# A product-key expert layer: the first group's gates ahead of the late query jobs, two query tiles in gather places, and the residual and norm with tokens on partitions

### What does this kernel compute?

```python
def peer_ffn(x, wq, sub_keys, u_tab, v_tab):
    '''PEER: y = sum_heads sum_{e in top16} softmax(score)_e * v_e * gelu(u_e . x).'''
    ...
        qv = (xi @ wq).reshape(B, PEER_BLOCK, PEER_HEADS, 2, half)
...
    x = _layer_norm(DN_ALPHA * x + peer_ffn(x, peer_wq, peer_keys, peer_u, peer_v), ln2_g, ln2_b)
```

### Which lines change?

In SP's and POOL's lists: tiles 3 and 4 go into two gather places (number 11, the last of `uv_rows`, and number 12, `spare`) at the very start, without a wait; tiles 6, 7 and 5 follow, each when the ring slot's old jobs are over. Gather 9 now waits for eight jobs and gather 10 for ten. The wait for the keys moves from the head of PE's list into `scores`. `FIRST` is 9, so seven jobs are in the loop. On ACT `exp(0)` comes right behind `query_out(6)` and `scores_out(2)`. The last head's groups are 4, 4, 2, 2, 2, 1, 1. The residual is added with tokens on partitions, straight from PSUM (`combine`, DVE); ACT's `accum_out` gives the row sums and the squares; then the rows are normalised, turned by PE, and leave PSUM with gain and shift in one instruction per 128 columns, half of them on ACT and half on DVE. A small Sqrt ahead of the last `totals` brings the table in. The third tile for the next stage waits for `combined`, as it goes into the slot of `xtok`.

```diff
-    FIRST = 10
+    FIRST = 9
...
-        for i, n in enumerate((4, 4, 4, 4) if g + 1 < U else (4, 4, 4, 2, 1, 1)):
+        for i, n in enumerate((4, 4, 4, 4) if g + 1 < U else (4, 4, 2, 2, 2, 1, 1)):
...
+        query = {n: query_tile(C, n) for n in range(PH)}
+        query[3], query[4] = places[NS - 2], places[NS - 1]
...
-                for n in range(TS, JOBS // 2):
-                    sp.wait_ge(S["job"], 2 * (n - TS) + 2)
-                    sp.dma_start(query_tile(C, n), A["peer_wq"][l_ * 8 + n, :, :]).then_inc(S[f"loaded{n % TS}"], 16)
+                for n in (3, 4, 6, 7, 5):
+                    if n >= 5:
+                        sp.wait_ge(S["job"], 2 * (n % WQ_AHEAD) + 2)
+                    sp.dma_start(query[n], A["peer_wq"][l_ * 8 + n, :, :]).then_inc(S[f"loaded{n}"], 16)
                 sp.wait_ge(S["dots"], ROWS)
                 for n in range(MIX_AHEAD):
+                    if n == 2:
+                        sp.wait_ge(S["combined"], 2 * TT)
...
+                    if j in (NS - 4, NS - 3):
+                        pool.wait_ge(S["job"], 8 if j == NS - 4 else 10)
                     if j == FEWER:
                         pool.wait_ge(S["job"], JOBS)
...
                 def scores(h):
                     pe.wait_ge(S["q_out"], 2 * h + 2)
+                    pe.wait_ge(S["keys"], 16)
...
-                pe.wait_ge(S["keys"], 16)
                 for j in range(FIRST):
                     job(j)
...
+                        if t and k == 4:
+                            pe.wait_ge(S["normed_a"], 1)
+                        elif k % 4 == 0:
+                            pe.wait_ge(S["normed"], 2 * t + k // 4 + 1)
...
-                    if q == 0:
-                        scores(4)
+                    if q in (1, 3, 5, 7):
+                        scores(4 + q // 2)
                     if FIRST + q < JOBS:
                         job(FIRST + q)
...
+                def totals(t):
+                    for c in range(2):
+                        act.wait_ge(S["combined"], 2 * t + c + 1)
+                        part = y[:, t, c * 512:(c + 1) * 512]
+                        act.activation(part, part, ACT.Copy, accum_out=total[:, t, c:c + 1]).then_inc(S["total"], 1)
+
+                def squares(t):
+                    act.wait_ge(S["mean"], t + 1)
+                    act.activation(uv[:, 0, 0:D] if t else xtok[:, 0, :], y[:, t, :], ACT.Square, bias=mean[:, t:t + 1],
+                                   accum_out=spread[:, t:t + 1]).then_inc(S["squares"], 1)
...
-                for j in range(FIRST):
-                    query(j)
+                for j in range(FIRST - 1):
+                    query_out(j)
                     if j in (1, 3):
                         rows_out(j // 2)
                         scores_out(j // 2)
-                    if j in (6, 8):
-                        scores_out(j // 2 - 1)
...
-                exp(0)
+                    if j == 6:
+                        scores_out(2)
+                        exp(0)
...
+                def combine(t):
+                    dve.wait_ge(S["sums"], (t + 1) * PH * TOPK)
+                    for c in range(2):
+                        cols = slice(c * 512, (c + 1) * 512)
+                        dve.scalar_tensor_tensor(out=y[:, t, cols], in0=xtok[:, t, cols], scalar=DN_ALPHA,
+                                                 in1=C.bank[2 * t + c][:, :], op0=ALU.mult, op1=ALU.add)\
+                           .then_inc(S["combined"], 1)
```

More of the change, by code:

```diff
@@ L3106, in turn_back @@
                     for k in range(KT):
[L3107 to L3109 removed]
+                        if t and k == 4:
+                            pe.wait_ge(S["normed_a"], 1)
+                        elif k % 4 == 0:
+                            pe.wait_ge(S["normed"], 2 * t + k // 4 + 1)
+                        ins = pe.transpose(C.bank[4 + 2 * t + k // 4][:, (k % 4) * P:(k % 4) * P + P],
                                            y[:, t, k * P:(k + 1) * P], C.sq["ident"])
[L3111 removed]
+                        if k % 4 == 3:
                             ins.then_inc(S["y_turned"], 1)
[L3114 to L3125, removed]
                 for q, (g, i, j0, size) in enumerate(groups):
@@ L3164, in exp, with query_out @@
                        .then_inc(S["exp"], 1)
-                def y_out(t):
-                    act.wait_ge(S["sums"], (t + 1) * PH * TOPK)
-                    for c in range(2):
-                        act.activation(y[:, t, c * 512:(c + 1) * 512], C.bank[2 * t + c][:, :], ACT.Copy)\
-                           .then_inc(S["y"], 1)
-                def query(j):
+                def query_out(j):
                     act.wait_ge(S["job"], j + 1)
@@ L3223, in _ @@
                     ins.then_inc(S["diag"], 1)
-                    if q and FIRST + q - 1 < JOBS:
-                        query(FIRST + q - 1)
-                    if q in (1, 3, 5, 7):
-                        scores_out(4 + q // 2)
+                    if FIRST - 1 + q < JOBS:
+                        query_out(FIRST - 1 + q)
+                    if q in (0, 2, 4, 6, 8):
+                        scores_out(3 + q // 2)
                     if i == PARTS - 1 and g + 1 < U:
                         exp(g + 1)
-                    if q == PH * PARTS + 1:
-                        y_out(0)
-                    if q == PH * PARTS + 10:
-                        mean_out(0)
-                    if q == PH * PARTS + 14:
+                    if q == PH * PARTS + 6:
+                        totals(0)
+                    if q == PH * PARTS + 9:
                         squares(0)
-                    if q == PH * PARTS + 18:
                         root(0)
-                    if q == PH * PARTS + 22:
-                        shift(0)
-                y_out(1)
-                mean_out(1)
+                    if q == PH * PARTS + 16:
+                        for k in range(0, 4):
+                            out(k, 0)
+                act.activation(total[:, 0, 0:1], total[:, 0, 0:1], ACT.Sqrt, scale=0.0, bias=C.eps[3])\
+                   .then_inc(S["table"], 1)
+                totals(1)
                 squares(1)
                 root(1)
-                shift(1)
+                act.wait_ge(S["inverse_root"], 2)
+                act.wait_ge(S["shift"], 2)
+                act.activation(y[:, 1, 512:D], y[:, 1, 512:D], ACT.Identity, scale=spread[:, 1:2], bias=shift[:, 1:2])\
+                   .then_inc(S["normed_a"], 1)
+                for k in range(0, 4):
+                    out(k, 1)
             @block.vector
@@ L3371, in _ @@
                     if q == PH * PARTS + 5:
-                        update(0)
+                        combine(0)
+                    if q == PH * PARTS + 8:
+                        centre(0)
                     if q == PH * PARTS + 12:
-                        centre(0)
-                    if q == PH * PARTS + 20:
-                        scaled(0)
-                update(1)
+                        scaled(0, 2)
+                    if q == PH * PARTS + 16:
+                        for k in range(4, KT):
+                            out(k, 0)
+                combine(1)
                 centre(1)
-                scaled(1)
+                scaled(1, 1)
+                for k in range(4, KT):
+                    out(k, 1)
         S.close()
```

86 lines of the change are left out of this document (32 added, 54 removed).

### What did one profiled run look like?

The page is one execution under the profiler, slowest core; times in us unless marked ns, Lnnn a source line. Parts: engine busy times, 40 slices in busy tenths (PEclk is TensorE's granted clock), DMA queues, the critical chain, the costliest instruction groups (busy, mean ns, idle before and its releaser), DMA issues. The chain is left out here.

```text
span 3141.6 us, 43733 instructions
## 1 busy us (share of the span) xinstructions
PE 2677.4 (85%) x17100; PEld 1887.6 (60%) x17100; DVE 1989.9 (63%) x4148; ACT 1177.5 (37%) x2228; POOL 664.2 (21%) x570
## 2 busy tenths in 40 slices
PE   7998888879999799978877778769997897777876
PEld 4895778768888689865433333338996643333333
DVE  3555665548999556545766777645644566777764
ACT  3233545338888445422222222234452222222222
POOL 0001000000005000003444444510000254445441
PEclk8998999989999999989998999989998999999998
DMA  6541000229999433419999999974342899999996
GB/s 263 229 173 45 2 3 3 115 109 352 371 377 372 153 136 110 173 68 377 392 421 422 421 421 421 421 280 140 117 161 81 341 393 422 421 421 421 422 421 280
DMA packets 120812, 838.25 MB, mean 267 GB/s; under 512 B 15382, under 2 KB 18232, under 8 KB 19480
## 3 DMA queue, kind: packets, MB, share of 16 engines
q0 software_dynamic: 77600, 564.43, 43.8%
q1 hardware_dynamic: 43000, 270.95, 22.8%
HBM read 834.02 MB, written 1.05 MB: 266 GB/s over the span
## 5 line engine op out<-in xcount | busy, mean ns | idle before, releaser
L3133 PE MATMUL bank<-uv_rows,peer_diag 128*128 128x512 f32 x1600 | 776.6, 639 | 217.5 <-ACT peer_diag L3221 217.5
L3133 PEld LDWEIGHTS bank<-uv_rows,peer_diag 128*128 128x128 f32 x1600 | 318.8, 204 | 658.5 <-issue 373.7
L3361 DVE CUSTOM_DVE_ANT_0 uv_rows<-uv_rows,ring 128x1024 f32<-128x1024 f32 x400 | 480.4, 1222 | 213.9 <-DMA uv_rows<-in_peer_uv,peer_index 212.2
L3060 POOL DMA_INDIRECT uv_rows<-in_peer_uv,peer_index x400 | 466.7, 1167 | 603.9 <-PE bank L3133 507.7
L1814 DVE TENSOR_TENSOR moe_halves<-ring,moe_halves 128x1024 fp32r<-128x1024 f32 x240 | 285.6, 1222 | 29.6 <-ACT moe_halves L1751 27.3
L3215 ACT ACTIVATE peer_gelu<-peer_act 128x4 f32<-128x4 f32 (+1 forms) x132 | 27.0, 205 | 658.3 <-DVE peer_act L3361 658.3
L1751 ACT ACTIVATE moe_halves<-ring 128x1024 fp32r<-128x1024 f32 x240 | 248.9, 1059 | 42.0 <-PE bank L155 41.9
L3221 ACT ACTIVATE peer_diag<-square,peer_wts 128x128 f32<-128x128 f32 x512 | 164.0, 390 | 259.4 <-DVE peer_wts L3368 241.7
L153 PE MATMUL bank<-x_halves,x_weights 128*128 128x256 f32 x800 | 234.9, 294 | 28.9 <-DVE x_weights L2599 26.4
L2599 DVE TENSOR_TENSOR x_weights<-ring,x_weights 128x1024 fp32r<-128x1024 f32 x116 | 140.7, 1224 | 159.7 <-ACT x_weights L2439 159.2
L154 PE MATMUL bank<-x_halves,x_weights 128*128 128x256 f32 x800 | 227.8, 285 | 0.0
(11 more groups left out here) (597 smaller groups left out, 5225.5 us busy)
## 6 DMA issues: line engine op xcount, KB each, us to landing
ring<-in_moe SPq DMA_DIRECT2D x96, 1024.0 KB, 6.8
ring<-in_w_in SPq DMA_DIRECT2D x83, 1024.0 KB, 5.0
ring<-in_mod_rows SPq DMA_DIRECT2D x16, 1024.0 KB, 4.8
ring<-in_peer_wq SPq DMA_DIRECT2D x16, 1024.0 KB, 6.7
ring<-in_w_out SPq DMA_DIRECT2D x12, 1024.0 KB, 6.7
ring<-in_mod_w SPq DMA_DIRECT2D x8, 1024.0 KB, 17.7
ring<-in_w_branch SPq DMA_DIRECT2D x8, 1024.0 KB
uv_rows<-in_peer_uv,peer_index POOLq DMA_INDIRECT x400
```

The lines of the kernel that those rows point to most:

```text
L3060: pool.indirect_dma_start(out=row(j), out_offset=None, in_=A["peer_uv"], in_offset=bass.IndirectOffsetOnAxis(ap=index[:, g, k:k + 1], axis ...
L3133: ins = pe.matmul(C.bank[2 * t + c][:, :], diag[:, q % 2, i, :], row(j)[:, D + c * 512:D + (c + 1) * 512], start=(j % (PH * TOPK) == 0), s ...
L3361: dve.tensor_tensor_reduce(u, u, xtok[:, t, :], 1.0, 0.0, ALU.mult, ALU.add, acts[:, g % 2, j % TOPK:j % TOPK + 1]).then_inc(S["dots"], 1)
```

### How long did it take before?

| | |
|---|---|
| median of 3 runs | 3149.7 us (3142.31 to 3150.46) |
| the profiled execution: its own time | 3143.38 us |
| its span (first to last instruction) | 3141.6 us |
| busy: PE, DVE, ACT, POOL | 2677.4, 1989.9, 1177.5, 664.2 us |
| moved by DMA | 838.25 MB, mean 267 GB/s |
| `peer`, first layer | from 1390.3 us to 2102.0 us |
| `peer`, second layer | from 2421.4 us to 3135.3 us |

### What was expected?

Bound taken: serial start, 66.3 us of PE, then DMA at 2.49 us a gather from gather 33, serial end. Layers -4.2 and -7.2, together -11.4 from the median 3149.7, gave 3138.3 us; range 3121 to 3151.

### What happened to the run time?

Change in run time: -0.26%.

| | before | after |
|---|---|---|
| median of 15 runs | 3145.41 us (3141.5 to 3151.08) | 3137.91 us (3131.06 to 3143.03) |
| ratio, 95% interval | | 0.9974 (0.9965 to 0.9983) |
| profiled execution | 3143.38 us | 3138.16 us |
| its span, mean PE clock | 3141.6 us, 0.941 | 3136.4 us, 0.936 |

The account below looks back on a forecast made before the run.

Parts of the forecast that it names:

- Keys: Stage's start: PE starts with the barrier at about 1390.3 instead of waiting for the keys until 1396.1: -5.8 us.
- The rival in which PE does not start with the barrier: Stage's start: something hidden under the keys' wait shows, all 5.8 us lost in both layers: 3150 us; chance 0.05.
- The first gates: Early part: exp(0) on ACT at 1428.9 instead of 1440.1, -11.15 us, so PE's first group starts at 1438.6.
- the lateness of ACT: ACT's unnamed wait at scores_out(2), 3.25 and 5.27 us idle in the two layers, taken to return unchanged.
- The first rival: ACT's late scores_out(2) does not come back; first group at about 1433, -14 us in all: 3124; chance 0.2.
- What is put between: PE, first group to end of job 15: one more group (6.86) and one more job (3.46), +10.3 us.
- the second rival: Clock falls in PE's wait ahead of the third group, or the end gains less: +8.4 us, 3147; chance 0.27.
- The held place: Gather 10 waits for job 9, DMA runs dry some 7 us: third group +3.4 us, fourth some 0.3.
- The end: Stage's end: PE's lag -2.6 us (first layer), -5.6 (second); per layer, chain behind PE -4.8, third tile +0.4.
- The three parts: Stage's time: serial start up to 1449.8, 66.3 us of PE, DMA-paced part from gather 33, serial end behind.
- The sum: First layer -4.2 us, second -7.2, together -11.4, applied to the median 3149.7: 3138.3 us.
- the outcome with the largest chance, 0.51: Whole kernel faster by over 0.3%; against it slower, 0.10, and no change that can be told, 0.39.

Follow-up runs that it names:

- the other execution of before: The kernel before run once more, unchanged: 3148.93 us.
- tiles only: The kernel before with one edit, tiles 3 and 4 in two late gather places and gathers 9 and 10 waiting for eight and ten jobs: 3147.32 us.
- The end alone: The changed kernel with its early part put back as in the kernel before: 3135.55 us, ratio to before 0.9966.
- FEWER at 44: The changed kernel with eleven more gathers going by the eleven places, without waiting for job 15 (FEWER was 33): 3112.96 us, ratio to before 0.9898.
- the kernel with both: The changed kernel with FIRST at 10 and FEWER at 44: 3104.0 us, ratio to before 0.9865.
- FIRST at 10: The changed kernel with FIRST 10 instead of 9, so job 9 stands ahead of PE's first group again: 3103.26 us, ratio to before 0.9853.

### Why was the prediction right in its sum, and where it was not?

The forecast was 3138.3 us and the median 3137.9, but it is luck that they stand so close. The forecast is 3149.7 less 11.4; over fifteen runs the kernel before has a median of 3145.4, 4.3 less than that, and the gain by the medians is 7.5, 3.9 less than foreseen. The two cancel. By the profiled executions the forecast was 3132.0, and 3138.2 was measured, though the two stages had together become shorter by just the 11.4 us (9.3 against the other execution of before). Term by term:

- **Keys:** -5.8 us foreseen, -5.8 measured (PE 0.03 us behind the start, 5.81 before). The rival in which PE does not start with the barrier fell. By the rule of "Runtime: NRT & Kernel Launch" of the Trainium skill (Instruction fetch mechanics), a branch out of the fetched pages stalls; these rows show no such stall here.
- **The first gates: the step that failed.** "With the lateness of ACT unchanged" took a wait of one execution for a part of the program. The exp came 18.1 us earlier, not 11.15, and the first group 16.6 and 15.7. The first rival had the place right (42.7 us foreseen, 42.9 measured, bound by gather 3's landing), and its total wrong. The prediction also took that wait for part of what held `exp(0)`. It was query 9: with the exp behind `scores_out(2)` it came 11.0 us earlier (39.4 for the 50.4 of tiles only), where the prediction counted 5.4.
- **What is put between:** 80.3 us from the first group to the end of job 15 foreseen, 84.2 measured. Group and job are the 10.3 foreseen. Undersized were the clock (10.04 for 8.60 in the first group, and 5.40 for 3.60 behind the wait, which is the second rival's mechanism: +3.2) and the wait ahead of the third group (4.26 for 3.4). Together +1.3 and +1.5 us for gather 33, where +2.8 was foreseen: the first group came 5 us earlier than foreseen, 4 us more were spent behind it, and that the two all but cancel is luck too.
- **The held place:** gather 10 goes out right behind job 9, with DMA idle, as foreseen. Its dot came 5.81 us after issue, where 6.5 was taken, and gather 11's 4.02 us behind that (8.59 after issue), where 2.5 was taken. "DMA: Bandwidth & Descriptors" of the Trainium skill (Anatomy of one DMA) gives 4.4 for one transfer by its fit, an estimate that these two rows don't bear out. Five gathers had been issued by the time of the first dot, 1.24 us apart; that they hold each other up is likely, but no run here tests it.
- **The end:** the chain of 7.9 was 8.5: PE's turning took 1.97 us where 1.1 was counted, with DVE's four copies behind it. The 0.4 for the third tile did not come, as DMA is idle from 2098.5 on, 2.4 us ahead of the stage's end. So the chain gave 4.3 us, where these two terms make 4.4. The lag of 3.5 was 3.6 and 4.4. The size against before was too large in the second layer: 9.1 us there was a clock of one execution. The end alone brought 10.7 us (7 to 14) where the prediction's terms make 17.0 (2.6 + 5.6 + 9.6 - 0.8).
- **The three parts:** the prediction took gather 33 as the point from which 223 gathers follow, and the place of the tiles as worth nothing. With FEWER at 44 gather 33 came 16.5 us earlier in the first layer and the last dot only 10.5; in the kernel with both, gather 33 came 5.6 us earlier than with FIRST at 10 alone and the last dot no earlier. And the tiles' place was worth 7.5 us in the first layer once the order was right. What counts is the transfers' idle time over the whole early part, not the moment of one gather.
- **The sum:** -11.4 foreseen. The medians differ by 7.5 (5.3 to 11.0 by the interval). By the ratio that is 0.26% (0.17 to 0.35), below the 0.3% that the outcome with the largest chance, 0.51, wanted, though the interval reaches over it.

What the prediction did not look at is the order's other side: PE had idle time ahead of the first group, and the job moved out of there would have fitted into it. It counted the job and group put behind (10.3 us) and the wait of gather 10, and did not ask what FIRST at 10 would do: 35 to 38 us.

### What carries over to other kernels?

Where a long stage runs at the rate of the transfers, keep a ledger of their idle time from the first transfer on: a change earlier in the stage is worth the bytes that it lets travel sooner, whatever it does to the engine that looked busy. Before a job is moved behind a group, see whether the engine idles ahead of that group, and which held buffers wait for the job. And a wait with no named cause in one profiled execution is to be looked for in a second one before a forecast is built on it.

### What did the runs show of the hardware?

- The same instructions of the kernel before came with an unnamed wait of ACT (3.25 and 5.27 us, in both layers) in one execution and without it in another, as in all kernels that shared them up to there.
- The first group's 16 matmuls took 7.13 us behind 0.5 to 1.1 us of idle time (three executions, both layers), and 8.57 to 10.05 behind 3.6 to 10.1 us (nine executions). Of two levels, 1.2 and 2.4 GHz, the lower one held for part of the slow ones (granted clock 0.50 at 1440 to 1443 in the changed kernel, 1.00 throughout the group with FIRST at 10). How long it held was not the program's alone: twenty matmuls took 8.85, 10.55 or 11.85 us behind the same 2.8 us.
